# A decoder block on eight cores: the first norm's token sums taken ahead of the transposes, and the first two feed-forward chunks with one output phase

## The chip, the cores and the metric

The program runs on all 8 cores of one Trainium2 chip. Each core computes one sequence of the batch of eight; the cores exchange nothing. The metric is the device time in microseconds (us) of the slowest core. Three runs of the kernel before gave 2535.08, 2614.03 and 2851.15 us; the median is 2614.03 us.

## What is computed

Per core there are 2048 tokens of width 1024. The block is a conditioned feed-forward part, a pair of token mixers with a merge, a second feed-forward part and a last norm. The change touches the load of `x`, the first norm and both feed-forward parts:

```python
def rmsnorm(x, g):
    y = xf * lax.rsqrt(jnp.mean(xf * xf, axis=-1, keepdims=True) + EPS)
    return (y * g).astype(x.dtype)

def modulate(x, g, shift, scale):
    return rmsnorm(x, g) * (1 + scale[:, None, :]) + shift[:, None, :]

def swiglu(h, w_in, w_out):
    a, b = jnp.split(h @ w_in, 2, axis=-1)
    return (jax.nn.silu(a) * b) @ w_out

mod = (jax.nn.silu(c) @ w_cond + b_cond).reshape(B, 3, 3, D)
h = modulate(x, g_norm[0], mod[:, 0, 0], mod[:, 0, 1])
x = x + 0.5 * mod[:, 0, 2][:, None, :] * swiglu(h, w_ffn1_in, w_ffn1_out)   # D_FF = 2816
...                                                                           # mixers and merge
h = modulate(x, g_norm[2], mod[:, 2, 0], mod[:, 2, 1])
x = x + 0.5 * mod[:, 2, 2][:, None, :] * swiglu(h, w_ffn2_in, w_ffn2_out)
```

## The kernel before, in words

**Layout.** Activations lie transposed: features on the partitions, tokens along the row. `xT` is the float32 residual stream, 8 feature chunks (`dc`) of 128 by 2048 tokens; `hT` is the bf16 input of the matmuls. Tokens are handled in four blocks (`tb`) of 512. Each engine has its own instruction stream, written out by hand, and waits on semaphores.

**Start.** SyncE (SP) loads `x` as 16 tiles of 128 tokens by 1024 features into four buffers `xs`; a buffer is loaded again once TensorE (PE) has transposed it (L122, L123). After the fourth tile SP sends three small constants. TensorE transposes a tile in 8 matmuls (L160) into two banks, ScalarE (ACT) and VectorE (DVE) copy one bank each into `xT` (L168, L175), and the next tile's transposes wait for both copies. After every four tiles ScalarE squares the block's 8 chunks (L694) into two buffers and TensorE adds them over the partitions with a matrix of ones (L674, float32). That gives the sum of squares of each token in every partition. ScalarE takes the root (L704), VectorE the reciprocal (L385). After the fourth block TensorE computes the first two of nine conditioning groups (L217, 128 one-column matmuls with `wM`, which lies where `hT` will be). Then VectorE forms `x * (g * (1 + scale)) * rstd` (L399) and ScalarE adds the shift (L406), chunk by chunk through two buffers, for blocks 0 and 1. Blocks 2 and 3 get this inside the feed-forward part, after the segments (0, 1) and (1, 0).

**Feed-forward part.** The 2816 hidden features are cut into chunks `c` of 2, 4, 4, 4, 4 and 4 tiles of 128. For a chunk and a token block (a segment), TensorE computes for each tile 8 matmuls of `a` (L488) and 8 of `b` (L494), ScalarE applies silu (L543), VectorE multiplies (L553) into `actb[c % 2]`. The segments run (0,0) (0,1) (1,0) (1,1) (0,2) (0,3) (1,2) (1,3), and then block by block for chunks 2 to 5. After the segment (c, 3), for c from 1 to 4, the output phase of chunk c - 1 follows: 32 results (8 feature chunks by 4 blocks) of 2 or 4 matmuls each (L517), and VectorE adds each, times the gate, to `xT` (L562). The last output phase takes chunks 4 and 5 together. The same code serves both feed-forward parts.

**Weights.** GpSimd (POOL) issues the weight transfers, in one queue, each after the wait that frees its buffer: `wA` for the input weights (two buffers), `wB` for the output weights (two), and one buffer `wC` for the conditioning weights of the other seven groups, in 14 halves. TensorE uses a half in 32 one-column matmuls (L234) after the even blocks of each chunk and in the middle of an output phase, in the first feed-forward part alone.

The functions that the diff touches, with the profile's line numbers:

## Time and profile before

| | before |
|---|---|
| runs, us | 2535.08, 2614.03, 2851.15 |
| profiled execution: first to last instruction, slowest core | 2536.8 us |
| the eight cores in it | 2526.4 to 2536.8 us |
| TensorE busy | 2313.2 us, 91% of the span |
| VectorE, ScalarE, GpSimd busy | 1229.4, 853.5, 268.1 us |
| mean granted TensorE clock, slowest core | 0.964 |
| start until the first feed-forward matmul | 95.36 us |

The profile gives the span and no separate time for its own execution; the fastest of the runs, 2535.08 us, agrees with it. The table of stretches gives, for a stretch in us from the start, each engine's busy time with its number of instructions, then the granted clock as a share of 2.4 GHz, the DMA engines' busy share and GB/s. A timeline row gives start, duration, engine, line, operation, `out<-in`, shapes and count, and in brackets the idle time before it and what ended that.

### The profile page before, as it was taken

What the parts mean: (1) busy time and instruction counts of PE and PEld (TensorE: products, weight loads), DVE (VectorE), ACT (ScalarE), POOL (GpSimd) and SP (SyncE); (2) the same over time, 40 slices, a digit from 0 to 9 for tenths busy, and PEclk for the clock granted to TensorE, in tenths of its full rate; (3) what the DMA queues carried; (4) which work ended last, traced back from release to release, by engine and by line L of the source; (5) the groups of instructions that cost most, each with busy time, mean ns of one, the idle gap of its engine ahead of it and who ended that gap; (6) DMA issues with size and microseconds to landing.
All of it is one profiled execution on the core that took longest, in us unless ns stands there. A gap on an engine that the chain in (4) does not pass through costs nothing.

```text
span 2536.8 us, 43368 instructions; the slowest of 8 cores (2526.4 to 2536.8 us)
## 1 busy us (share of the span) xinstructions
PE 2313.2 (91%) x15216; PEld 1311.4 (52%) x15216; DVE 1229.4 (48%) x2276; ACT 853.5 (34%) x1327; POOL 268.1 (11%) x284
## 2 busy tenths in 40 slices
PE   6779999998999999878899998899997789999986
PEld 3333444443444444456666666688885334444433
DVE  1424424428466656755555554455556243444255
ACT  3420011025455555355555556111124311101122
POOL 1000000012011111111111101000013100000021
PEclk9899999999999999989999999999998899999988
DMA  9636434551014402232332304875653023320002
GB/s 216 86 47 102 69 60 74 75 76 17 1 31 63 74 20 30 30 54 33 31 33 31 34 20 60 195 176 149 168 160 80 16 34 50 51 44 7 17 18 116
DMA packets 167920, 167.88 MB, mean 66 GB/s; under 512 B 47200, under 2 KB 146528, under 8 KB 163616
## 3 DMA queue, kind: packets, MB, share of 16 engines
q0 software_dynamic: 111136, 85.01, 25.5%
q1 hardware_dynamic: 56576, 80.09, 10.7%
q8 instruction: 131, 2.15, 0.3%
q14 instruction: 77, 0.63, 0.1%
HBM read 225.96 MB, written 19.92 MB: 97 GB/s over the span
## 4 chain that ended last, share of the span: by engine, by line
PE 79%; DVE 8%; issue 4%; ACT 3%; DMA 3%; POOL 2%; SPq 0%; DVEq 0%; ACTq 0%; POOLq 0%
PE psum L517 12%; PE psum L488 11%; PE psum L494 11%; PE psum L838 9%; PE psum L835 4%; PE psum L1243 4%; PE psum L1457 4%; PE psum L1445 4%; PE psum L1226 4%; PE psum L1202 3%; PE psum L1206 2%; PE psum L1435 2%; PE psum L1473 2%; PE psum L674 1%; DVE rstd L385 1%
## 5 line engine op out<-in xcount | busy, mean ns | idle before, releaser
L488 PE MATMUL psum<-hT,wA 128*128 128x512 bf16 x1408 | 345.0, 389 | 36.9 <-ACT sa L543 28.4
L553 DVE TENSOR_TENSOR actb<-psum,sa 128x512 bf16<-128x512 f32 x176 | 121.3, 692 | 508.5 <-PE psum L494 480.5
L1282 ACT ACTIVATE d_P<-psum 128x1024 bf16<-128x1024 f32 (+1 forms) x320 | 276.3, 896 | 209.3 <-PE psum L1226 120.6
L543 ACT ACTIVATE sa<-psum 128x512 bf16<-128x512 f32 x176 | 104.5, 597 | 701.6 <-PE psum L488 701.6
L494 PE MATMUL psum<-hT,wA 128*128 128x512 bf16 x1408 | 334.9, 381 | 0.0
L517 PE MATMUL psum<-actb,wB 128*128 128x512 bf16 x1408 | 327.4, 385 | 7.2 <-DVE actb L553 2.0
L562 DVE SCALAR_TENSOR_TENSOR xT<-psum,gatef,xT 128x512 f32<-128x512 f32 x320 | 234.5, 749 | 98.7 <-PE psum L517 77.3
L488 PEld LDWEIGHTS psum<-hT,wA 128*128 128x128 bf16 x1408 | 139.2, 100 | 210.7 <-issue 54.4
L517 PEld LDWEIGHTS psum<-actb,wB 128*128 128x128 bf16 x1408 | 135.5, 99 | 196.9 <-issue 55.8
L494 PEld LDWEIGHTS psum<-hT,wA 128*128 128x128 bf16 x1408 | 138.7, 99 | 169.6 <-issue 6.1
L1243 PE MATMUL psum<-d_V,d_P 128*128 128x129 bf16 x2176 | 183.3, 226 | 26.0 <-DVE d_oall L1311 25.9
L1226 PE MATMUL psum<-d_Q,d_K 70*128 70x512 bf16 (+7 forms) x640 | 186.6, 361 | 15.3 <-ACT d_P L1282 15.3
L1243 PEld LDWEIGHTS psum<-d_V,d_P 128*128 128x128 bf16 x2176 | 150.0, 101 | 82.9 <-issue 38.6
L1015 DVE SCALAR_TENSOR_TENSOR r_R<-r_R,psum 128x512 f32<-128x512 f32 x120 | 82.0, 683 | 122.2 <-PE psum L901 122.2
L1512 ACT ACTIVATE m_s<-psum 128x256 f32<-128x256 f32 x128 | 47.9, 385 | 265.8 <-PE psum L1445 265.7
L1202 PE MATMUL psum<-hT,wB 128*128 128x512 bf16 x512 | 123.3, 385 | 13.6 <-DVE d_K L1296 10.5
L838 PE MATMUL psum<-wA,hT 128*128 128x512 bf16 x512 | 121.5, 380 | 4.2 <-ACT r_v L919 4.2
L1457 PE MATMUL psum<-m_gin,wA 128*128 128x256 bf16 x1024 | 122.2, 273 | 3.1 <-DMA m_gin<-ret_sp 3.1
L835 PE MATMUL psum<-hT,wA 128*128 128x512 bf16 x512 | 120.9, 379 | 0.0
L1457 PEld LDWEIGHTS psum<-m_gin,wA 128*128 128x128 bf16 x1024 | 99.9, 98 | 15.4 <-issue 3.8
L1530 DVE SCALAR_TENSOR_TENSOR xT<-psum,gatef,xT 128x256 f32<-128x256 f32 x256 | 102.7, 476 | 0.1
L1546 DVE TENSOR_TENSOR m_t<-psum,m_s 128x256 f32<-128x256 f32 x64 | 27.1, 424 | 134.5 <-PE psum L1457 111.2
(145 smaller groups left out, 2906.7 us busy)
## 6 DMA issues: line engine op xcount, KB each, us to landing
m_gin<-ret_sp SPq DMA_DIRECT2D x32, 1024.0 KB, 5.9
wA<-w_ffn_in POOLq DMA_DIRECT2D x20, 1024.0 KB, 15.1
wC<-w_cond POOLq DMA_DIRECT2D x14, 1024.0 KB, 9.7
m_din<-diff_sp SPq DMA_DIRECT2D x32, 384.0 KB, 3.3
wB<-w_ffn_out POOLq DMA_DIRECT2D x10, 1024.0 KB, 9.0
xs<-x SPq DMA_DIRECT2D x16, 512.0 KB, 11.1
ret_sp<-r_gst SPq DMA_DIRECT2D x32, 256.0 KB, 2.9
out<-ost SPq DMA_DIRECT2D x16, 512.0 KB, 2.8
```

The lines of the kernel that those rows point to most:

```text
L488: a = pe.matmul(pa[:, :], lhsT=wa[:, kc, ft * 128:(ft + 1) * 128], rhs=t.hT[:, kc, tsl(tb)], start=kc == 0, stop=kc == KC - 1)
L494: b = pe.matmul(pb[:, :], lhsT=wb[:, kc, ft * 128:(ft + 1) * 128], rhs=t.hT[:, kc, tsl(tb)], start=kc == 0, stop=kc == KC - 1)
L517: o = pe.matmul(po[:, :], lhsT=wo[:, ft, dc * 128:(dc + 1) * 128], rhs=t.actb[q % 2][:, ft, tsl(tb)], start=(q, ft) == terms[0], stop=(q, ...
L553: dve.tensor_tensor(out=t.actb[c % 2][:, ft, tsl(tb)], in0=t.ps[2 + n % 2][:, :], in1=t.sa[n % 2][:, :], op=ALU.mult).then_inc(s.f_act[i], 1)
L562: dve.scalar_tensor_tensor(out=t.xT[:, dc, tsl(tb)], in0=t.ps[OUT_BANK[m]][:, :], scalar=t.gatef[:, i * 8 + dc:i * 8 + dc + 1], in1=t.xT[: ...
L835: i = pe.matmul(r_bank(t, p)[:, :], lhsT=w[:, kc, cc * 128:(cc + 1) * 128], rhs=t.hT[:, kc, tsl(tb)], start=kc == 0, stop=kc == KC - 1)
L838: i = pe.matmul(r_bank(t, p)[:, :], lhsT=t.hT[:, kc, tok], rhs=(wv if part == 1 else wg)[:, kc, :], start=kc == 0, stop=kc == KC - 1)
L1202: m = pe.matmul(bank[:, :], lhsT=w[:, kc, :], rhs=t.hT[:, kc, tsl(i // 2)], start=kc == 0, stop=kc == KC - 1)
L1226: i = pe.matmul(bank[:, off:512], lhsT=t.d_K[qkv_set(h)][m][r, tsl(kt, 128)], rhs=t.d_Q[qkv_set(h)][m][r, qb * 512 + off:(qb + 1) * 512], ...
L1243: i = pe.matmul(acc(t, slot, 129), lhsT=t.d_P[g % 4][:, m, j * 128:(j + 1) * 128], rhs=t.d_V[qkv_set(h)][:, kt, 0:129], start=kt == 0 and ...
L1282: act.activation(out=t.d_P[g % 4][:, :, off:512], in_=t.psum[:, 1024 * (g % 2):1024 * (g % 2 + 1)].rearrange("p (m c) -> p m c", m=2)[:, : ...
L1457: i = pe.matmul(t.ps[4 * yc + 2][:, 0:TB], lhsT=wro[:, kc, ys], rhs=t.m_gin[k % 2][:, kc, :], start=kc == 0, stop=kc == 15)
```

## The change

The conditioning and the matmuls are computed as before; what changes is this.

1. **Sums from the tiles as loaded.** In `xs` a token is a partition, so ScalarE's Square with an accumulator gives 128 tokens' sums of squares at once (`act_x_tile`), for each tile, ahead of the copy of its transposes. The squares themselves go to a scratch buffer. SP's reload of a buffer now waits for this too.
2. **rstd on GpSimd, spread by TensorE.** Per block VectorE forms mean + eps (128x4), GpSimd raises it to the power -0.5, VectorE multiplies the unit matrix by it (128x512), one ones-matmul puts it on all partitions, and ScalarE copies it out (`xrb`). The 32 float32 ones-matmuls, 32 squares, 4 roots and 4 reciprocals of the first norm are gone, of which two reciprocals stood inside the feed-forward part.
3. **Banks.** The transposes alternate between two pairs of banks, so tile k waits for the copies of tile k - 2.
4. **x times rstd kept.** VectorE forms `xn = xT * rstd` for blocks 0 and 1 during the load, two chunks behind each of tiles 8 to 15. `xn` of block 0 lies in `wB`, that of block 1 in `actb[1]`. After the conditioning, scale and shift are one instruction a chunk: three chunks on ScalarE, five on VectorE.
5. **GpSimd's queue.** The load of `wA` for chunk 1 no longer waits for twelve tiles and stands with the first `wC` half behind `wM` and the first `wA`. The first two `wB` loads wait until block 0's `xn` is used. The halves of `wC` have other places.
6. **Output phases.** Chunks 0 and 1 share one, after (1, 3), 32 results of 6 matmuls; chunk 2's follows (3, 3) and chunk 3's (4, 3). This holds for both feed-forward parts. Each has 128 additions to `xT` instead of 160.

GpSimd's stream at the start, before (a row is an instruction, in brackets its waits; `wA_48` is the buffer of chunk 1, `wB_49` and `wB_50` those of the output weights of chunks 0 and 1):

```order
L140 DMA wM_44<-w_cond 128x8x1024
L140 DMA wM_45<-w_cond 128x8x1024
L425 DMA wA_47<-w_ffn_in 128x8x256 x2
L425 DMA wA_48<-w_ffn_in 128x8x512 [waits x_tr]
L425 DMA wA_48<-w_ffn_in 128x8x512
L245 DMA wC<-w_cond 128x8x512
L434 DMA wB_49<-w_ffn_out 128x2x1024
L434 DMA wB_50<-w_ffn_out 128x4x1024
```

and now, up to the second `wC` half:

```order
L145 DMA wM_44<-w_cond 128x8x1024
L145 DMA wM_45<-w_cond 128x8x1024
L512 DMA wA_47<-w_ffn_in 128x8x256 x2
L512 DMA wA_48<-w_ffn_in 128x8x512 x2
L336 DMA wC<-w_cond 128x8x512
L152 TENSOR_TENSOR xrs<-xvar,nhalf 128x4 [waits ones,x_var]
L152 TENSOR_TENSOR xrs<-xvar,nhalf 128x4 [waits x_var] x3
L521 DMA wB_49<-w_ffn_out 128x2x1024 [waits h_act,h_dve]
L521 DMA wB_50<-w_ffn_out 128x4x1024
```

The powers stand behind seven transfers with no wait between them, and the `wB` loads behind the powers and the use of `xn`.

GpSimd's stream in the first feed-forward part, before, from behind the constants:

```order
L425 DMA wA_47<-w_ffn_in 128x8x512 [waits f_pb0]
L425 DMA wA_47<-w_ffn_in 128x8x512
L245 DMA wC<-w_cond 128x8x512 [waits wC_done] x2
L425 DMA wA_48<-w_ffn_in 128x8x512 [waits f_pb0]
L425 DMA wA_48<-w_ffn_in 128x8x512
```

and now:

```order
L336 DMA wC<-w_cond 128x8x512 [waits wC_done]
L512 DMA wA_47<-w_ffn_in 128x8x512 [waits f_pb0]
L512 DMA wA_47<-w_ffn_in 128x8x512
L336 DMA wC<-w_cond 128x8x512 [waits wC_done]
L512 DMA wA_48<-w_ffn_in 128x8x512 [waits f_pb0]
```

The second `wC` half no longer stands behind chunk 2's input weights, which wait for the segment (0, 3).

VectorE's stream at the end of the load, now, from tile 15's copy to the first product of the feed-forward part:

```order
L191 COPY xT<-psum 128x4x128 [waits x_tr]
L197 TENSOR_SCALAR xvar<-xss 128x4 [waits n_sq0]
L233 TENSOR_TENSOR xn_102<-xT,ntmp_97 128x512 [waits x_dve,x_rb] x2
L208 TENSOR_TENSOR xdg<-id_51,xrs 128x512 [waits x_pow,x_bc]
L354 TENSOR_TENSOR modT<-psum,bcond 128x16 [waits mod_w,const0]
L341 SCALAR_TENSOR_TENSOR gs<-modT,gnorm 128x8 [waits mod]
L247 TENSOR_SCALAR hT<-xn_101,gs,modT 128x512 [waits mod,x_xn]
L247 TENSOR_SCALAR hT<-xn_101,gs,modT 128x512 [waits x_xn] x4
L247 TENSOR_SCALAR hT<-xn_102,gs,modT 128x512 [waits x_xn] x5
```

Before, the place of the last three rows was held by 16 rows of L399, each waiting for ScalarE's use of its buffer.

The diff, cut:

```diff
...
-NOUT = 5 * 32
+NOUT = 4 * 32
+OUT_GROUPS = [(0, 1), (2,), (3,), (4, 5)]
+GROUP_OF = {c: n for n, chunks in enumerate(OUT_GROUPS) for c in chunks}
+H_ACT = (1, 4, 7)
+H_DVE = (0, 2, 3, 5, 6)
...
-    return 32 * (c + 1) if c < 4 else NOUT
+    return 32 * (GROUP_OF[c] + 1)
...
@@ -120,6 +124,7 @@
     for k in range(NT):
         if k >= 4:
             sp.wait_ge(s.x_tr, 2 * (k - 3))
+            sp.wait_ge(s.n_sq[0], k - 3)
         sp.dma_start(out=t.xs[k % 4][:, :], in_=d.x[k * 128:(k + 1) * 128, :]).then_inc(s.xin[k % 4], 16)
...
     pool_ffn_in(pool, d, t, s, 0, 0)
-    pool.wait_ge(s.x_tr, 24)
     pool_ffn_in(pool, d, t, s, 0, 1)
     pool_mod_half(pool, d, t, s, 0)
+    pool.wait_ge(s.ones, 3)
+    for tb in range(NB):
+        pool.wait_ge(s.x_var, tb + 1)
+        pool.tensor_tensor(out=t.xrs[:, 4 * tb:4 * tb + 4], in0=t.xvar[:, 4 * tb:4 * tb + 4], in1=t.nhalf[:, 0:4],
+                           op=ALU.pow).then_inc(s.x_pow, 1)
+    pool.wait_ge(s.h_act, 3)
+    pool.wait_ge(s.h_dve, 5)
     pool_ffn_out(pool, d, t, s, 0, 0)
...
-def pe_x_tiles(pe, t, s, tb):
...
-def act_x_tiles(act, t, s, tb):
...
-def dve_x_tiles(dve, t, s, tb):
...
+def x_banks(t, k):
+    return (t.ps[4], t.ps[5]) if k % 2 == 0 else (t.ps[0], t.ps[1])
...
+def pe_x_tile(pe, t, s, k):
...
+    for half in range(2):
+        if k >= 2:
+            pe.wait_ge(s.x_act if half == 0 else s.x_dve, k - 1)
+        for j in range(4):
...
+        i.then_inc(s.x_tr, 1)
...
+def act_x_tile(act, t, s, k):
+    act.wait_ge(s.xin[k % 4], 16 * (k // 4 + 1))
+    if k >= 2:
+        act.wait_ge(s.n_sq[0], k - 1)
+    act.activation(out=t.sqj[k % 2][:, :], in_=t.xs[k % 4][:, :], func=AF.Square,
+                   accum_out=t.xss[:, k:k + 1]).then_inc(s.n_sq[0], 1)
+    act.wait_ge(s.x_tr, 2 * k + 1)
+    act.activation(out=t.xT[:, 0:4, k * 128:(k + 1) * 128],
+                   in_=x_banks(t, k)[0][:, :].rearrange("p (a b) -> p a b", a=4), func=AF.Copy).then_inc(s.x_act, 1)
...
+def dve_x_tile(dve, t, s, k):
+    dve.wait_ge(s.x_tr, 2 * k + 2)
+    dve.tensor_copy(out=t.xT[:, 4:8, k * 128:(k + 1) * 128],
...
+def dve_x_var(dve, t, s, tb):
+    dve.wait_ge(s.n_sq[0], 4 * tb + 4)
+    dve.tensor_scalar(out=t.xvar[:, 4 * tb:4 * tb + 4], in0=t.xss[:, 4 * tb:4 * tb + 4], scalar1=1.0 / D, scalar2=EPS,
+                      op0=ALU.mult, op1=ALU.add).then_inc(s.x_var, 1)
...
+def dve_x_diag(dve, t, s, tb):
...
+    dve.wait_ge(s.x_pow, tb + 1)
...
+    dve.tensor_tensor(out=t.xdg[:, :, :], in0=t.id32[:, :].rearrange("p (a b) -> p a b", a=1).to_broadcast([128, 4, 128]),
+                      in1=t.xrs[:, 4 * tb:4 * tb + 4].rearrange("p (a b) -> p a b", b=1).to_broadcast([128, 4, 128]),
+                      op=ALU.mult).then_inc(s.x_dg, 1)
...
+def pe_x_bcast(pe, t, s, tb):
...
+    pe.wait_ge(s.x_dg, tb + 1)
+    pe.matmul(t.ps[6][:, :], lhsT=t.ones32[:, :], rhs=t.xdg[:, :, :].rearrange("p a b -> p (a b)"), start=True,
+              stop=True).then_inc(s.x_bc, 1)
...
+def act_x_rstd(act, t, s, tb):
+    act.wait_ge(s.x_bc, tb + 1)
+    act.activation(out=t.xrb[tb][:, :], in_=t.ps[6][:, :], func=AF.Copy).then_inc(s.x_rb, 1)
...
+def dve_x_norm(dve, t, s, tb, dc):
...
+    dve.wait_ge(s.x_act if dc < 4 else s.x_dve, 4 * tb + 4)
+    dve.wait_ge(s.x_rb, tb + 1)
+    dve.tensor_tensor(out=t.xn[tb][:, dc, :], in0=t.xT[:, dc, tsl(tb)], in1=t.xrb[tb][:, :],
+                      op=ALU.mult).then_inc(s.x_xn, 1)
...
+def act_x_h(act, t, s, tb):
+    for dc in H_ACT:
+        act.wait_ge(s.x_xn, 8 * tb + dc + 1)
+        act.activation(out=t.hT[:, dc, tsl(tb)], in_=t.xn[tb][:, dc, :], func=AF.Identity, scale=t.gs[:, dc:dc + 1],
+                       bias=t.modT[:, dc:dc + 1]).then_inc(s.h_act, 1)
...
+def dve_x_h(dve, t, s, tb):
+    for dc in H_DVE:
+        dve.wait_ge(s.x_xn, 8 * tb + dc + 1)
+        dve.tensor_scalar(out=t.hT[:, dc, tsl(tb)], in0=t.xn[tb][:, dc, :], scalar1=t.gs[:, dc:dc + 1],
+                          scalar2=t.modT[:, dc:dc + 1], op0=ALU.mult, op1=ALU.add).then_inc(s.h_dve, 1)
...
+def dve_x_block(dve, t, s, tb):
...
+    for dc in range(KC):
...
+        dve.wait_ge(s.x_rb, tb + 1)
...
+        dve.scalar_tensor_tensor(out=t.ntmp[n % 2][:, :], in0=t.xT[:, dc, tsl(tb)], scalar=t.gs[:, dc:dc + 1],
+                                 in1=t.xrb[tb][:, :], op0=ALU.mult, op1=ALU.mult).then_inc(s.nT[0], 1)
...
+def act_x_block(act, t, s, tb):
...
+        act.wait_ge(s.nT[0], n + 1)
+        act.activation(out=t.hT[:, dc, tsl(tb)], in_=t.ntmp[n % 2][:, :], func=AF.Identity,
+                       bias=t.modT[:, dc:dc + 1]).then_inc(s.nA[0], 1)
...
 def pool_ffn1(pool, d, t, s):
+
+    pool_mod_half(pool, d, t, s, 1)
     pool_ffn_in(pool, d, t, s, 0, 2)
-    for c in range(1, 6):
-        pool_mod_half(pool, d, t, s, 3 * c - 2)
-        if c < 5:
-            pool_mod_half(pool, d, t, s, 3 * c - 1)
-            if c + 2 < 6:
-                pool_ffn_in(pool, d, t, s, 0, c + 2)
-            pool_mod_half(pool, d, t, s, 3 * c)
-            if c + 1 < 6:
-                pool_ffn_out(pool, d, t, s, 0, c + 1)
-        if c == 4:
-            pool_ret_in(pool, d, t, s, 0)
+    pool_mod_half(pool, d, t, s, 2)
+    pool_ffn_in(pool, d, t, s, 0, 3)
+    pool_mod_half(pool, d, t, s, 3)
+    for c in (2, 3):
+        pool_ffn_out(pool, d, t, s, 0, c)
+    pool_mod_half(pool, d, t, s, 4)
+    pool_mod_half(pool, d, t, s, 5)
+    pool_ffn_in(pool, d, t, s, 0, 4)
+    pool_mod_half(pool, d, t, s, 6)
+    pool_mod_half(pool, d, t, s, 7)
+    pool_mod_half(pool, d, t, s, 8)
+    pool_ffn_in(pool, d, t, s, 0, 5)
+    pool_ffn_out(pool, d, t, s, 0, 4)
+    for n in (9, 10, 11):
+        pool_mod_half(pool, d, t, s, n)
+    pool_ret_in(pool, d, t, s, 0)
+    pool_ffn_out(pool, d, t, s, 0, 5)
+    for n in (12, 13):
...
     wa, wb = (t.wA[ka % 2][:, q * KC * fw:(q + 1) * KC * fw].rearrange("p (k c) -> p k c", k=KC) for q in range(2))
     if tb == 0:
         pe.wait_ge(s.wA[ka % 2], landed(A_PARTS, ka))
-    if c == 0:
-        pe.wait_ge(s.nA[i], (tb + 1) * KC)
+    if c == 0 and i == 0 and tb < 2:
+        pe.wait_ge(s.h_act, 3 * (tb + 1))
+        pe.wait_ge(s.h_dve, 5 * (tb + 1))
+    elif c == 0:
+        pe.wait_ge(s.nA[i], (tb + 1 if i else tb - 1) * KC)
...
 def pe_ffn_out(pe, t, s, i, chunks, tb, dc):
-    c = chunks[0]
-    m = 32 * c + tb * KC + dc
+    m = 32 * GROUP_OF[chunks[0]] + tb * KC + dc
...
+MOD_AT = {(1, 0): 0, (1, 2): 1, (2, 0): 3, (2, 2): 4, (3, 0): 5, (3, 2): 6, (4, 0): 8, (4, 2): 9, (5, 0): 11, (5, 1): 12,
+          (5, 2): 13}
+MOD_IN_OUT = {1: 2, 3: 7, 4: 10}
...
 def pe_ffn_body(pe, t, s, i):
     for c, tb in SEG[1:]:
...
         pe_ffn_in(pe, t, s, i, c, tb)
-        if i == 0 and c and tb % 2 == 0:
-            pe_mod_half(pe, t, s, 3 * (c - 1) + tb // 2)
-        if 1 <= c < 5 and tb == 3:
+        if i == 0 and (c, tb) in MOD_AT:
+            pe_mod_half(pe, t, s, MOD_AT[c, tb])
+        if tb == 3 and c in (1, 3, 4):
+            chunks = (0, 1) if c == 1 else (c - 1,)
             for m in range(32):
-                pe_ffn_out(pe, t, s, i, (c - 1,), m // 8, m % 8)
+                pe_ffn_out(pe, t, s, i, chunks, m // 8, m % 8)
                 if i == 0 and m == 15:
-                    pe_mod_half(pe, t, s, 3 * c - 1)
+                    pe_mod_half(pe, t, s, MOD_IN_OUT[c])
...
 def pe_start(pe, t, s):
     pe.wait_ge(s.id32, 16)
-    for tb in range(NB):
-        pe_x_tiles(pe, t, s, tb)
-        for j in range(KC):
-            if j == 0 and tb >= 2:
-                pe.wait_ge(s.n_sd[0], tb - 1)
-            elif j == 0 and tb == 0:
-                pe.wait_ge(s.ones, 3)
-            pe.wait_ge(s.n_sq[0], 8 * tb + j + 1)
-            pe.matmul(stat_bank(t, 0, tb)[:, :], lhsT=t.ones32[:, :], rhs=t.sq[j % 2][:, :], start=j == 0,
-                      stop=j == KC - 1).then_inc(s.n_mm[0], 1)
+    for k in range(NT):
+        pe_x_tile(pe, t, s, k)
+        if k in (5, 9, 13):
+            pe_x_bcast(pe, t, s, k // 4 - 1)
+    pe_x_bcast(pe, t, s, 3)
     pe_mod0(pe, t, s)
     pe_ffn_in(pe, t, s, 0, 0, 0)
...
 def act_start(act, t, s):
-    for tb in range(NB):
-        act_x_tiles(act, t, s, tb)
-        if tb == 0:
+    for k in range(NT):
+        act_x_tile(act, t, s, k)
+        if k == 3:
             act.wait_ge(s.const0, 3 * 16)
...
-    act_norm_sd0(act, t, s, 3)
-    act.wait_ge(s.mod, 1)
-    act_norm_block(act, t, s, 0, 0)
-    act_norm_block(act, t, s, 0, 1)
+        if k in (6, 10, 14):
+            act_x_rstd(act, t, s, k // 4 - 1)
+    act_x_rstd(act, t, s, 3)
+    act.wait_ge(s.mod, 2)
+    act_x_h(act, t, s, 0)
+    act_x_h(act, t, s, 1)
     act_ffn_in(act, t, s, 0, 0, 0)
...
-def act_norm_sd0(act, t, s, tb):
...
 def dve_start(dve, t, s):
...
-    for tb in range(NB):
-        dve_x_tiles(dve, t, s, tb)
-        if tb >= 2:
-            dve_norm_rstd(dve, t, s, 0, tb - 2)
+    for k in range(NT):
+        dve_x_tile(dve, t, s, k)
+        if k % 4 == 0 and k:
+            dve_x_diag(dve, t, s, k // 4 - 1)
+        if k % 4 == 3:
+            dve_x_var(dve, t, s, k // 4)
+        if 8 <= k:
+            for dc in (2 * (k % 4), 2 * (k % 4) + 1):
+                dve_x_norm(dve, t, s, k // 4 - 2, dc)
+    dve_x_diag(dve, t, s, 3)
     dve_mod0(dve, t, s)
-    dve_norm_block(dve, t, s, 0, 0)
-    dve_norm_block(dve, t, s, 0, 1)
+    dve_x_h(dve, t, s, 0)
+    dve_x_h(dve, t, s, 1)
...
+    x = Arena(nc, A, A + 16384)
...
-    x = Arena(nc, A + 8192, A + 16384)
-    t.rstd0 = t.rstd + [x(f"rstd0{k}", [128, 512], F32) for k in range(2)]
+    t.sqj = [nc.alloc_sbuf_tensor_at(f"sqj{k}", [128, D], BF16, offset=N + 2048 * k) for k in range(2)]
+    t.xdg = nc.alloc_sbuf_tensor_at("xdg", [128, 4, 128], F32, offset=C - 2048)
+    t.xrb = t.ntmp + t.rstd
+    t.xn = [nc.alloc_sbuf_tensor_at(f"xn{k}", [128, KC, 512], F32, offset=at) for k, at in enumerate((t.wB0, A + 16384))]
...
```

## Rows read from the trace of the kernel before

**Rows 1.** The page's first line, and a stretch of the first feed-forward part.

```profile
span 2536.8 us, 43368 instructions; the slowest of 8 cores (2526.4 to 2536.8 us)
...
320.00:340.00 20.00, 20.00 (x122) 9.50 (x121) 3.52 (x6) 3.59 (x6) 0.89 (x1) 1.00 0.60 99
```

**Rows 2.** Timelines of TensorE and, in one row, VectorE, 0 to 97 us.

```profile
6.71 1.94 PE L160 MATMUL psum<-id,xs 128*128 128x128 f32 x8 [6.71 <-DMA xs<-x]
...
16.57 1.94 PE L160 MATMUL psum<-id,xs 128*128 128x128 f32 x8 [1.58 <-DMA xs<-x]
...
82.03 2.92 PE L217 MATMUL psum<-c_bf,wM 128*128 128x1 bf16 x111
...
87.56 1.42 DVE L399 SCALAR_TENSOR_TENSOR ntmp<-xT,gs,rstd 128x512 f32<-128x512 f32 x2
...
95.36 3.57 PE L488 MATMUL psum<-hT,wA 128*128 128x512 bf16 x8 [8.55 <-ACT hT L406]
```

**Rows 3.** Transfers: KB each, us from issue to landing; x tiles 4 and 7, wM's second, wA's first.

```profile
xs<-x SPq DMA_DIRECT2D x1, 512.0 KB, 17.3
...
xs<-x SPq DMA_DIRECT2D x1, 512.0 KB, 17.8
...
wM<-w_cond POOLq DMA_DIRECT2D x1, 2048.0 KB, 48.5
wA<-w_ffn_in POOLq DMA_DIRECT2D x1, 512.0 KB, 52.1
```

**Rows 4.** GpSimd's DMA queue, 10 to 20 us, then 50 to 60: packets, MB, share.

```profile
q0 software_dynamic: 560, 1.15, 75.2%
...
q0 software_dynamic: 1866, 0.95, 77.6%
```

**Rows 5.** Groups by line and shape, whole program: busy us, mean ns of one.

```profile
L1282 ACT ACTIVATE d_P<-psum 128x1024 bf16<-128x1024 f32 x224 | 221.2, 1024 | 156.9 <-PE psum L1226 120.6 <-PE psum L1229 21.7 <-PE psum L1243 13.5
...
L385 DVE RECIPROCAL rstd<-rstd 128x512 f32<-128x512 f32 x16 | 53.5, 3346 | 7.3 <-ACT rstd L378 7.3
...
L1322 DVE TENSOR_TENSOR d_oall<-d_o 128x512 f32<-128x512 f32 x32 | 22.1, 692 | 3.3
...
L186 DVE TENSOR_SCALAR sublnB<-sublnB 128x128 f32<-128x128 f32 x1 | 0.2, 217 | 0.0
```

**Rows 6.** The ones-matmul at the start, GpSimd's power in the mixers: ns min/median/max.

```profile
L674 PE MATMUL psum<-sq,ones x64: 592/593/1193, 23.9 to 81.6; 128*128 128x512 f32 x64
...
L805 POOL TENSOR_TENSOR r_mv<-r_mv,nhalf x64: 548/753/766, 655.8 to 1084.5; 128x1 f32<-128x1 f32 x64
```

**Rows 7.** TensorE's timeline, 124 to 197 us: the three stalls.

```profile
124.07 3.57 PE L488 MATMUL psum<-hT,wA 128*128 128x512 bf16 x8 [5.28 <-ACT sa L543]
...
145.18 3.44 PE L488 MATMUL psum<-hT,wA 128*128 128x512 bf16 x8 [4.48 <-ACT sa L543]
148.45 1.89 PE L494 MATMUL psum<-hT,wA 128*128 128x512 bf16 x8
...
192.55 0.99 PE L234 MATMUL psum<-c_bf,wC 128*128 128x1 bf16 x32 [11.13 <-DMA wC<-w_cond]
193.40 3.22 PE L488 MATMUL psum<-hT,wA 128*128 128x512 bf16 x8
```

**Rows 8.** GpSimd's timeline, 168 to 200 us; and the page's line on wC's transfers.

```profile
169.92 0.90 POOL L245 DMA_DIRECT2D wC<-w_cond  x1
...
wC<-w_cond POOLq DMA_DIRECT2D x14, 1024.0 KB, 9.7
```

**Rows 9.** TensorE's timeline: output phases of chunks 0, 1, and 0 of the second part.

```profile
211.17 8.49 PE L517 MATMUL psum<-actb,wB 128*128 128x512 bf16 x26 [1.16 <-DVE xT L562]
...
220.30 10.09 PE L517 MATMUL psum<-actb,wB 128*128 128x512 bf16 x32
...
301.70 13.97 PE L517 MATMUL psum<-actb,wB 128*128 128x512 bf16 x64
...
2079.61 19.02 PE L517 MATMUL psum<-actb,wB 128*128 128x512 bf16 x58 [0.38 <-DVE xT L562]
```

More of the change, by code:

```diff
@@ new lines, in pe_x_bcast @@
+def pe_x_bcast(pe, t, s, tb):
+    if tb == 0:
+        pe.wait_ge(s.ones, 3)
+    else:
+        pe.wait_ge(s.x_rb, tb)
+    pe.wait_ge(s.x_dg, tb + 1)
[9 more added lines that the diff above has]
+                      op=ALU.mult).then_inc(s.x_xn, 1)
```

82 lines of the change are left out of this document (32 added, 50 removed).

## The prediction

> **What bounds the kernel now.** I read the page first, then the table of stretches, then the timelines of TensorE where it is not full. The span is 2536.8 us, and from about 200 us on a stretch of the first feed-forward part has TensorE busy for all its 20 us at a granted clock of 1.00 [rows 1]. There only fewer or better packed matmuls would help, and the change removes no matmul there. What it can win lies in four kinds of places: the start before the first feed-forward matmul at 95.36 us [rows 2], two stalls behind a norm block, a stall on a weight transfer [rows 7], and the output phases of chunk 0, whose matmuls do not follow each other at full rate [rows 9]. I take them in that order. My sum is against the profiled span; the fastest of the three runs shown agrees with it within 2 us, and their median is 3% above both.
>
> **The start: when does x arrive?** Before, tiles 0 to 3 were transposed as they landed, at 6.71 to 16.57 us, 3.3 us apart [rows 2]. Tile 4 was issued when tile 0 was transposed (6.71 + 1.94 = 8.65) and took 17.3 us, so it landed at 26.0; tile 7, issued at 18.5, took 17.8 and landed at 36.3 [rows 2, 3]. So tiles land 3.4 us apart while GpSimd's queue is full, with a gap of 9.5 where three small constants pass. The queue's own row explains the pace: 560 packets in 10 us on 16 engines at 75.2% are 0.215 us for a 2 KB packet [rows 4]. A tile is 8 packets of 4 KB per engine, and 3.35 / 8 = 0.42 leaves 0.20 for each of these: the two queues take turns. After 36 us the kernel before asked too late: ScalarE and TensorE were busy with squares and ones-matmuls. Now a tile costs ScalarE a 1024-wide square (a 1024-wide activation took 1.02 [rows 5]) and a half as wide copy, at most 2.0 us. VectorE has a copy, two products and, on every fourth tile, the unit-matrix product, at 0.69 each [rows 5], 2.1 to 2.8 us; TensorE has 1.94. All are under 3.35, so the transfers set the pace. Tile 4 lands at 26.0, tile 12 at 26.0 + 8 x 3.35 = 52.8. By then wM is through (it landed at 2.6 + 48.5 = 51.1 before [rows 3]; I take 53), and behind it comes the first wA in 512-byte packets of 0.776 x 160 / 1866 = 0.067 us [rows 4]. Tiles 13 to 15 then need 8 x 0.267 = 2.1 each: **x is in at 59.2**. Ends: 62.9 if the pace stays 3.35 throughout, 57 if the last tiles meet an empty queue (1.6 each).
>
> That tiles take turns with wM packet by packet fits rows 3 and 4. The Trainium skill (DMA: Bandwidth & Descriptors, Queues, rings and completion order) says that an engine drains a whole packet, typically 9 to 17 descriptors, of one queue before it turns to the other. By that rule 17 short descriptors of wA would pass for 8 of x, and the last three tiles would cost 8 x 0.20 + 17 x 0.067 = 2.7 each: the sum would be 1.8 us worse, within my range.
>
> **From the last tile to the first matmul.** Transposes 1.94 [rows 2]; VectorE's copy 0.69, the mean 0.2, two products 1.4, the unit-matrix product 0.69 [rows 5]; the ones-matmul 1.19, its slowest so far, as TensorE is nearly idle now [rows 6]; conditioning matmuls and their additions 87.56 - 82.03 = 5.5 [rows 2]. The power (0.75 [rows 6]) runs beside the two products. Then block 0: five scale-and-shift on VectorE. No row shows one of 512; 0.22 for 128 columns is the lower end, 0.69 for two inputs of 512 the upper [rows 5]. I take 0.45, nearer to the row of the same kind of operation, thus 2.3; ScalarE's three 512-wide ones are under 1.02 each and beside it. Sum 13.9: the first feed-forward matmul stands at 59.2 + 13.9 plus about 0.9 of hand-overs = **74**, against 95.4: **21.4 us**. Ends: 15.3 (62.9, 0.69 each, 1.2 more) and 24 (57).
>
> Does a weight become the wait? The first wA needs 128 packets per engine, 24 pass beside the tiles, 104 x 0.067 = 7.0 put it at 66, and up to 72 short packets of SP's late constants per engine at 71. That is under 74. The second wA, 2 MB, begins then; 1 MB takes 9.7 with its issue [rows 8], so it lands at 85 to 90; segment (1,0) begins at 74 + 8 x 1.75 + 2.5 for the slow clock of the first groups = 90.5. It is covered, but closely. The first `wB` loads, now behind block 0's use of `xn`, land before 110, for an output phase after 175.
>
> The power and the products read SBUF at once. In the mixers the same power took 0.55 to 0.77 us [rows 6]. The Trainium skill (SBUF — State Buffer, Who interferes with whom) says that a VectorE instruction with two SBUF inputs and a GpSimd one that reads SBUF shut each other out for a whole instruction. By that rule the last power would start 0.7 late and the sum be 0.7 us worse; the spread of that row is of this size.
>
> **The two stalls behind a norm block.** TensorE stood 5.28 and 4.48 us for a silu that was queued on ScalarE behind the block's 8 additions [rows 7]. VectorE began each block with a reciprocal of 3.35 [rows 5], plus a hand-over of 0.17; now neither is there, and the rest is the same. So 3.5 each goes, 1.8 and 1.0 stay: **7.0**. What is late next is the same silu. Behind the stalls 8 matmuls took 3.57 and 3.44 instead of 1.89 [rows 7]: the clock had fallen to its lower level. Behind 1.16 us of idle 26 matmuls took 8.49 [rows 9], with no such sign. I count it as regained, **3.2**; its other end is 0.
>
> **The stall on wC.** TensorE waited 11.13 us for the second half [rows 7], which GpSimd issued at 169.92, behind chunk 2's wA [rows 8]. Now it is issued once the first half is used, 60 us before its use. Gain 11.1, and 3.22 - 1.89 = 1.3 for the clock: **12.4**. The tightest halves are now the last, wanted one segment (14 us) after their issue, against 9.7 to land [rows 8]: nothing.
>
> **The output phases.** At full rate a matmul takes 13.97 / 64 = 0.218 [rows 9]. In chunk 0's phase 26 took 8.49 behind a wait of 1.16, and 32 took 10.09: 2.8 + 1.2 + 3.1 = 7.1 over full rate. In the second part 58 took 19.02 with 0.38 of wait: 6.8. These were results of 2 matmuls, 0.44 us of TensorE against VectorE's addition. Six matmuls are 1.31, so VectorE has time to spare, as it had for chunk 1's four with no wait [rows 9]. **13.9**, ends 12 and 14. The matmuls stay the same number; 64 additions less on VectorE are worth nothing by themselves.
>
> Sum: 21.4 + 7.0 + 3.2 + 12.4 + 13.9 = 57.9, so 2536.8 - 57.9 = **2479**. All low ends give 15.3 + 7.0 + 11.1 + 12 = 45 (2491), all high ones 61 (2476).
>
> **Rivals.**
> - *The start wins less.* If x keeps meeting a full queue, or the first or second wA lands last (they stand in one queue behind 4 MB), the first segments wait for weights instead of x. For it: DMA is busy all through this time. Against: rows 3 and 4 give the packets' order. A start gain of 8 to 14 gives 2486 to 2492, 1.8 to 2.0% faster. Chance 0.2.
> - *GpSimd's transfers hold the powers.* Seven transfers stand before the first power; if GpSimd stops until wM has landed (51 us), VectorE waits in tile 4's turn with the copies queued behind, x stops at about tile 7, and the remaining tiles land by 51 + 8 x 2.1 + 5 = 73. First matmul 88: 14 us lost, 2493. Against: before, it issued transfers one behind the other at 0.9 us each [rows 8]. Chance 0.06.
> - *A new wait for wC or wA in the first feed-forward part*, where GpSimd's order is new and strict: one of 10 us gives 2489. Chance 0.07.
> - *Slower than before.* The feed-forward parts are packed closer, with no pause between 74 and some 550 us; if the granted clock then falls, all is lost. Each part holds about 380 us of matmuls; 58 us over 760 is reached when the mean there falls from 1.00 to 0.93, and 0.9 gives 2563. Against: 1.00 in a stretch busy throughout [rows 1]. Chance 0.04.
>
> **How the numbers follow.** The forecast, 2479, has 0.63; its own range is 2470 to 2492. The range goes up to 2508, taking in the first three rivals and a run-to-run spread of 0.3%, and down to 2467. 2% is 50.7 us, about what a measurement here can tell from no change. The forecast's case is over it in nine of ten: 0.57; the rivals on the same side add 0.04: faster 0.61. Within 2%: 0.36. Slower by over 2% is the last rival's worse half: 0.03.
>
> **What would show it.** In the profile after: x's last transposes at about 59 us and the first feed-forward matmul at 74; after 80 us two idle times of 1 to 2 us before silu, with the next 8 matmuls at 1.9; no wait for wC; the shared phase of 192 matmuls in 42 us plus a half of wC; no wait on `xT` in it. I am wrong if a DMA is the releaser in front of the first or the fifth pair of matmul groups, or if the last tile is later than 63.

## The result, and the profile after

The changed kernel took 2483.24 us in its profiled execution, which is also the median of five. Taken side by side with the kernel before, it takes 0.978 of its time, with a 95% interval of 0.9764 to 0.9797. That is 2.2%, some 56 us. Two repeats of the same kernel gave 0.9776 [0.976, 0.9791] and 0.9773 [0.9759, 0.9787], with medians of 2480.77 and 2479.69. Executions of both kernels come in two states, and the 2614.03 us shown before belong to the slower one, in which the cores of a die show a lower granted clock, so all ratios and executions compared here are of the fast one, and the profiled 2536.8 us [rows 1] is the base.

The forecast was 2479 us, 57.9 us less. The span fell by 55.1. The page of the changed kernel, its first lines:

```profile
span 2481.7 us, 43054 instructions; the slowest of 8 cores (2470.5 to 2481.7 us)
...
PE 2278.2 (92%) x15160; PEld 1312.2 (53%) x15160; DVE 1178.9 (48%) x2226; ACT 841.6 (34%) x1315; POOL 273.9 (11%) x288
```

Where the time came from is read off rows that both programs have, by how much earlier each starts, on the slowest core of each (core 3 before, core 5 after):

| place in the program | before, us | after, us | gained so far |
|---|---|---|---|
| first feed-forward matmul | 95.36 | 76.75 | 18.6 |
| first wait in the last output phase, part 1 | 544.10 | 494.47 | 49.6 |
| last ones-matmul of the next norm | 608.75 | 560.80 | 47.95 |
| start of the mixers | 615.7 | 567.8 | 47.9 |
| their end, second feed-forward part | 1610.1 | 1562.7 | 47.4 |
| last output phase, part 2 | 2403.54 | 2349.86 | 53.7 |
| end of the span | 2536.8 | 2481.7 | 55.1 |

In the median of the eight cores the first feed-forward matmul stood at 94.6 before and 75.1 after, 19.5 earlier. A third of the gain stands at the first feed-forward matmul, 31.0 come in the rest of the first feed-forward part, about 6 in the second up to its last output phase, nothing between. One line of the table goes the wrong way, by 1.7 us, and the last one gains 1.4 where nothing was changed; both are taken up near the end.

**The start.** TensorE's timeline of the changed kernel, from tile 12 on (start, us, engine, line, operation, count, idle before and who ended it); it answers to [rows 2]:

```profile
54.12 1.94 PE L173 MATMUL psum<-id,xs 128*128 128x128 f32 x8 [2.00 <-DMA xs<-x]
57.51 1.94 PE L173 MATMUL psum<-id,xs 128*128 128x128 f32 x8 [1.44 <-DMA xs<-x]
59.24 1.92 PE L220 MATMUL psum<-xdg,ones 128*128 128x512 f32 x2
60.94 3.04 PE L173 MATMUL psum<-id,xs 128*128 128x128 f32 x16
68.00 2.04 PE L220 MATMUL psum<-xdg,ones 128*128 128x512 f32 x2 [4.02 <-DVE xdg L208]
69.84 3.60 PE L308 MATMUL psum<-c_bf,wM 128*128 128x1 bf16 x128
76.75 3.57 PE L588 MATMUL psum<-hT,wA 128*128 128x512 bf16 x8 [3.32 <-DVE hT L247]
```

TensorE waited for `x`, not for a neighbour engine, up to tile 13. Tiles 14 and 15 found it busy instead: the ones-matmul of block 2 stands ahead of them, and the two tiles are transposed in one row of 16. Tile 15 had landed at 60.35 (issued at 52.25, 8.1 to landing), its transposes ended at 63.98. What VectorE did then:

```profile
64.77 0.68 DVE L191 COPY xT<-psum 128x512 f32<-128x512 f32 x1
65.37 0.16 DVE L197 TENSOR_SCALAR xvar<-xss 128x4 f32<-128x4 f32 x1
65.44 1.29 DVE L233 TENSOR_TENSOR xn<-xT,ntmp 128x512 f32<-128x512 f32 x2
67.16 0.69 DVE L208 TENSOR_TENSOR xdg<-id,xrs 128x512 f32<-128x512 f32 x1 [0.44 <-POOL xrs L152]
73.61 0.17 DVE L354 TENSOR_TENSOR modT<-psum,bcond 128x16 f32<-128x16 f32 x1 [5.76 <-PE psum L308]
```

The scale-and-shifts that follow begin at 74.24; ten of them take 4.65, 0.465 each, so the five of block 0 end at about 76.56.

**The stalls and the output phase.** TensorE again, the rows that answer to [rows 7, 9]:

```profile
101.12 1.89 PE L588 MATMUL psum<-hT,wA 128*128 128x512 bf16 x8 [1.74 <-ACT sa L648]
...
116.84 1.89 PE L588 MATMUL psum<-hT,wA 128*128 128x512 bf16 x8 [0.95 <-ACT sa L648]
...
151.37 0.94 PE L325 MATMUL psum<-c_bf,wC 128*128 128x1 bf16 x32
...
165.98 20.88 PE L616 MATMUL psum<-actb,wB 128*128 128x512 bf16 x96
186.70 0.94 PE L325 MATMUL psum<-c_bf,wC 128*128 128x1 bf16 x32
187.51 20.88 PE L616 MATMUL psum<-actb,wB 128*128 128x512 bf16 x96
```

The two stalls are 1.74 and 0.95 us, from 5.28 and 4.48; the 8 matmuls behind each take 1.89 instead of 3.57 and 3.44, and so they do on all eight cores; the half of `wC` at 151.37 has no wait where 11.13 stood; and the shared phase runs its 192 matmuls at 0.2175 each, with no wait for `xT`.

### The profile page after: what moved, and what is told of

Same layout as the page of the kernel before. It is cut to its first block, busy times and chain, and to the rows that moved or that the text cites. A ratio compares the mean times of both kernels' runs of the same rounds, so it can differ in the third digit from the quotient of the medians.

```text
span 2481.7 us, 43054 instructions; the slowest of 8 cores (2470.5 to 2481.7 us)
## 1 busy us (share of the span) xinstructions
PE 2278.2 (92%) x15160; PEld 1312.2 (53%) x15160; DVE 1178.9 (48%) x2226; ACT 841.6 (34%) x1315; POOL 273.9 (11%) x288
## 4 chain that ended last, share of the span: by engine, by line
PE 80%; DVE 8%; issue 3%; ACT 3%; DMA 3%; POOL 2%; DVEq 0%; SPq 0%; POOLq 0%; ACTq 0%
PE psum L616 12%; PE psum L588 12%; PE psum L594 12%; PE psum L930 9%; PE psum L927 4%; PE psum L1335 4%; PE psum L1537 4%; PE psum L1318 4%; PE psum L1549 4%; PE psum L1294 4%; PE psum L1298 2%; PE psum L1527 2%; PE psum L1565 2%; DMA xs<-x 2%; PE psum L993 1%
## 5 line engine op out<-in xcount | busy, mean ns | idle before, releaser
L588 PE MATMUL psum<-hT,wA 128*128 128x512 bf16 x1408 | 340.6, 386 | 24.7 <-ACT sa L648 21.4
L616 PE MATMUL psum<-actb,wB 128*128 128x512 bf16 x1408 | 319.2, 386 | 2.0 <-DVE actb L658 2.0
L667 DVE SCALAR_TENSOR_TENSOR xT<-psum,gatef,xT 128x512 f32<-128x512 f32 x256 | 191.7, 750 | 127.6 <-PE psum L616 114.0
L1604 ACT ACTIVATE m_s<-psum 128x256 f32<-128x256 f32 x128 | 47.9, 385 | 265.5 <-PE psum L1537 265.5
L897 POOL TENSOR_TENSOR r_mv<-r_mv,nhalf 128x1 f32<-128x1 f32 x64 | 47.3, 739 | 397.2 <-DVE r_mv L1122 397.2
```

The source lines that it names most:

```text
L588: a = pe.matmul(pa[:, :], lhsT=wa[:, kc, ft * 128:(ft + 1) * 128], rhs=t.hT[:, kc, tsl(tb)], start=kc == 0, stop=kc == KC - 1)
L616: o = pe.matmul(po[:, :], lhsT=wo[:, ft, dc * 128:(dc + 1) * 128], rhs=t.actb[q % 2][:, ft, tsl(tb)], start=(q, ft) == terms[0], stop=(q, ...
L667: dve.scalar_tensor_tensor(out=t.xT[:, dc, tsl(tb)], in0=t.ps[OUT_BANK[m]][:, :], scalar=t.gatef[:, i * 8 + dc:i * 8 + dc + 1], in1=t.xT[: ...
```

## The experiments

The theory is the sum of the prediction: four separate places, each of which keeps its gain to the end. The rivals: the gains overlap, or one of them hides another; and for the start, that the transfers bound it, or that the chain behind the last tile does.

### One part at a time

**b1_out** is the kernel before with the shared output phase, and with GpSimd's order of the change except that the second half of `wC` stays behind chunk 2's input weights:

```
-NOUT = 5 * 32
+NOUT = 4 * 32
+OUT_GROUPS = [(0, 1), (2,), (3,), (4, 5)]
...
-        if 1 <= c < 5 and tb == 3:
+        if tb == 3 and c in (1, 3, 4):
+            chunks = (0, 1) if c == 1 else (c - 1,)
```

> The kernel before with the shared output phase of chunks 0 and 1 alone, in both feed-forward parts (the start, the reciprocals and the late second wC half stay as before). Theory that the parts add up: 14 us less than before (7 in each part; time ratio 0.9945), the wait of about 11 us for wC is still there, and the shared phase takes 42 us in place of 21.7 + 28.4. Rival, the phase's gain is given back (VectorE's later additions, or the strict GpSimd order with a new wait): under 7 us, with a new idle row of TensorE in the first feed-forward part.

0.995 [0.9928, 0.9973], 2527.24 in the profiled execution, span 2525.7. TensorE's rows:

```profile
193.15 1.00 PE L236 MATMUL psum<-c_bf,wC 128*128 128x1 bf16 x32 [12.09 <-DMA wC<-w_cond]
...
210.28 20.88 PE L528 MATMUL psum<-actb,wB 128*128 128x512 bf16 x96
...
231.80 20.88 PE L528 MATMUL psum<-actb,wB 128*128 128x512 bf16 x96
...
2073.79 41.60 PE L528 MATMUL psum<-actb,wB 128*128 128x512 bf16 x192
```

The wait for `wC` is still there, as it should be, and both output phases are full. The ratio is worth 13 us, with 7 to 18 in the interval, and the spans differ by 11.1; the forecast term was 13.9.

**b2_wc** is the kernel before with the second half of `wC` issued ahead of chunk 2's input weights:

```
 def pool_ffn1(pool, d, t, s):
+    pool_mod_half(pool, d, t, s, 1)
     pool_ffn_in(pool, d, t, s, 0, 2)
     for c in range(1, 6):
-        pool_mod_half(pool, d, t, s, 3 * c - 2)
+        if c > 1:
+            pool_mod_half(pool, d, t, s, 3 * c - 2)
```

> The kernel before with one swap in GpSimd's order: the second wC half is issued ahead of chunk 2's input weights. Theory that the stall was the order alone: the wait of 11.1 us is gone and the clock does not fall behind it, 12.4 us less (ratio 0.995). Rival, the transfer engines are short at this point and the wait moves to chunk 2's weights: under 4 us.

Two of its five executions can be compared, 2523.22 and 2523.23, with eight of the kernel before from 2535.66 to 2552.39, 2539.2 in the median: 16 us less, 12 at the least, and too few for an interval. The wait is gone and nothing takes its place. The first output phase begins at 195.66, and in the kernel before (second fence) at 208.55:

```profile
181.04 0.94 PE L234 MATMUL psum<-c_bf,wC 128*128 128x1 bf16 x32
...
195.66 1.46 PE L519 MATMUL psum<-actb,wB 128*128 128x512 bf16 x6
```

```profile
208.55 1.46 PE L517 MATMUL psum<-actb,wB 128*128 128x512 bf16 x6
```

That is 12.9 earlier, against 12.4 forecast. The two slowest cores did not start alike (first feed-forward matmul at 96.66 here, 95.36 before); in the median of the eight cores the phase begins at 194.3 instead of 207.1, 12.8 earlier, of which 0.7 was there at the first feed-forward matmul.

**b3_start** is the changed start and norm, with the output phases and GpSimd's order in the first feed-forward part as before:

```
-OUT_GROUPS = [(0, 1), (2,), (3,), (4, 5)]
...
-        if tb == 3 and c in (1, 3, 4):
+        if 1 <= c < 5 and tb == 3:
```

> The start and the norm of blocks 2 and 3 as changed, with the output phases and GpSimd's order in the first feed-forward part as before. Theory that the three parts of the change add up: first feed-forward matmul at 74 to 77 us, stalls of 1.7 and 1.0 us, the wait for the second wC half back (11 us), and 29 to 30 us less than before (ratio 0.988 to 0.9885), which with 13 for the output phases alone and 12.6 for the wC half alone gives the 55 of the whole change. Rival, part of the start's gain is given back at the wC half, whose transfer is waited for: under 24 us.

0.9867 [0.9851, 0.9882], median 2503.79, span 2504.2: 34 us, 30 to 38, somewhat more than the 29 to 30 expected. TensorE, on the slowest core:

```profile
75.98 3.57 PE L576 MATMUL psum<-hT,wA 128*128 128x512 bf16 x8 [3.33 <-DVE hT L245]
...
100.31 1.89 PE L576 MATMUL psum<-hT,wA 128*128 128x512 bf16 x8 [1.74 <-ACT sa L630]
...
161.56 0.99 PE L323 MATMUL psum<-c_bf,wC 128*128 128x1 bf16 x32 [10.85 <-DMA wC<-w_cond]
```

The wait for `wC` moved 31 us earlier with everything else and kept its size: it comes from an issue that TensorE's own progress releases, so no gain at the start could hide it. The three parts give 34 + 13 + 12.9 = 60, the whole 56 to 57: they add, within their intervals of 4 and 5 to 6 us to either side, and a rival in which one part hides more of another than these intervals allow is out.

### What sets the start

**a1_spread** puts block 2's ones-matmul behind tile 15, so that the last two tiles find TensorE free:

```
-        if k in (5, 9, 13):
-            pe_x_bcast(pe, t, s, k // 4 - 1)
+        if k in (5, 9, 15):
+            pe_x_bcast(pe, t, s, min(k // 4 - 1, 2))
```

> The changed kernel with the ones-matmul of block 2 moved from behind tile 13 to behind tile 15. In the changed kernel the last two tiles landed at 58.7 and 60.4 us and were transposed back to back from 60.9 on, behind that matmul. Theory that TensorE was behind by then: the last transposes end 1.7 us earlier, at about 62.3, and the first feed-forward matmul stands at about 75.1 in place of 76.75. Rival, the landing of the last tile sets the chain: the first feed-forward matmul within 0.5 us of 76.75.

```profile
62.24 1.07 PE L173 MATMUL psum<-id,xs 128*128 128x128 f32 x8 [0.99 <-DMA xs<-x]
```

One execution, 2481.3 us. The last tile was transposed as soon as it landed, but on this core it landed at 61.9; the transposes ended at 63.3 instead of 63.98, and the first feed-forward matmul stood at 76.59, no earlier (median of the eight cores 75.8, against 75.1). The late landing is not the edit's: the transposes of tile 11 already began at 52.33 instead of 51.06, ahead of the first instruction that the edit moves. From the landing to the first feed-forward matmul this core took 14.65, against 16.4 on the same core of the changed kernel, which fits the 1.7 expected. Over the eight cores, however, that stretch has the same median in both executions, 14.5. So the row of 16 cost its 1.7 us at most on the profiled core, and the edit gains nothing on the middle one.

**a2_late_w** holds all of GpSimd's early weight transfers back until its second power, so that the first eight tiles have the DMA engines to themselves:

```
...
+        if tb == 1:
+            for g in range(2):
+                v = t.wM[g][:, :].rearrange("p (k c) -> p k c", k=KC)
+                pool.dma_start(out=v, in_=rows(d.wcond[:, g * D:(g + 1) * D], KC)).then_inc(s.wM[g], 16)
+            pool_ffn_in(pool, d, t, s, 0, 0)
+            pool_ffn_in(pool, d, t, s, 0, 1)
+            pool_mod_half(pool, d, t, s, 0)
```

> The changed kernel with all of GpSimd's early weight transfers moved behind the second power, so that x has the DMA engines to itself until tile 8 or so. Theory that x and the weights take turns packet by packet: tiles 4 to 8 land 1.6 to 2.3 us apart in place of 3.4, x tile 8 is transposed before 30 us, and the weights then land about 25 us later than they did, so that the first feed-forward matmul is 5 to 15 us later than 76.75. Rival, x is paced by its own queue and its four buffers: tiles still 3.3 us apart.

TensorE at tile 3, then at the end of the start:

```profile
13.25 1.06 PE L174 MATMUL psum<-id,xs 128*128 128x128 f32 x8 [0.31 <-DMA xs<-x]
...
54.26 1.84 PE L309 MATMUL psum<-c_bf,wM 128*128 128x1 bf16 x64 [2.93 <-DMA wM<-w_cond]
...
69.75 1.84 PE L309 MATMUL psum<-c_bf,wM 128*128 128x1 bf16 x64 [13.64 <-DMA wM<-w_cond]
...
76.45 3.42 PE L589 MATMUL psum<-hT,wA 128*128 128x512 bf16 x8 [4.86 <-DVE hT L248]
```

Tiles 2 to 4 were transposed at 11.87, 13.25 and 15.19, 1.4 to 1.9 us apart, against 3.3 in [rows 2]: the pace of a tile is indeed about halved by the other queue. `x` was through at about 45 us, 15 earlier, and then TensorE stood 13.64 us for `wM`. The first feed-forward matmul began at 76.45, as in the changed kernel (77.1 in the median of the cores, against 75.1), not 5 to 15 us later as expected. So with `x` 15 us early nothing is won: `x`, `wM` and the first `wA` have to be in together (the two parts of the first `wA` landed at 72.0 and 76.1 here, and at 65.4 and 71.2 in the changed kernel; on one of the eight cores TensorE waited for it), and the order among them only changes which one is late.

**a5_pow** moves the last unit-matrix product ahead of the last two products, so that GpSimd's power runs beside an idle VectorE:

```
+        if k == 15:
+            dve_x_diag(dve, t, s, 3)
         if 8 <= k:
...
-    dve_x_diag(dve, t, s, 3)
```

> The changed kernel with the last unit-matrix product ahead of the last two products x times rstd, so that VectorE is idle while GpSimd forms the last power. In the changed kernel the powers took 1.03 and 1.01 us beside an idle VectorE and 1.31 twice beside products with two SBUF inputs. Theory that they shut each other out: the last power takes 1.0 here and the first feed-forward matmul is 0.3 to 0.5 us earlier than 76.75. Rival, 1.31 has another cause: still 1.3 for the last one.

GpSimd's last power, and what waited for it on VectorE:

```profile
64.25 1.01 POOL L152 TENSOR_TENSOR xrs<-xvar,nhalf 128x4 f32<-128x4 f32 x1 [8.48 <-DVE xvar L197]
```

```profile
65.43 0.69 DVE L208 TENSOR_TENSOR xdg<-id,xrs 128x512 f32<-128x512 f32 x1 [1.32 <-POOL xrs L152]
```

In the changed kernel (second row of the next fence; the first is its first power, beside an idle VectorE) and in a repeat of it, **a0_again** (last fence), the last power ran beside VectorE's products. Of the repeat was expected:

> The changed kernel once more, on the chip and beside the runs of the next three. Both theories: 2480 to 2484 us, first feed-forward matmul at 76 to 77.5 us; x is in at 60 to 62.

```profile
20.54 1.03 POOL L152 TENSOR_TENSOR xrs<-xvar,nhalf 128x4 f32<-128x4 f32 x1 [12.67 <-DVE xvar L197]
...
65.68 1.31 POOL L152 TENSOR_TENSOR xrs<-xvar,nhalf 128x4 f32<-128x4 f32 x1 [11.22 <-DVE xvar L197]
```

```profile
63.37 1.92 POOL L152 TENSOR_TENSOR xrs<-xvar,nhalf 128x4 f32<-128x4 f32 x1 [8.31 <-DVE xvar L197]
```

1.01 and 1.03 us beside an idle VectorE, 1.31 and 1.92 beside products that read two inputs from SBUF: 0.3 to 0.9 us more. The Trainium skill (SBUF — State Buffer, Who interferes with whom) says that a VectorE instruction with two inputs in SBUF contends with a GpSimd one that reads SBUF. These rows agree as far as GpSimd goes; VectorE's two products took 1.29 beside the power and 1.29 in a5_pow without it. That the edit gains the 0.3 to 0.5 us expected is not shown: the one execution took 2479.07, its first feed-forward matmul at 74.0 in the median of the cores, as in the repeat.

### A better version

Three changes of order shorten the chain behind the last tile. **a3_early** does the conditioning matmuls of group 0 behind tile 8 and of group 1 behind tile 12, while TensorE waits for `x`, has block 2's ones-matmul behind tile 15, and makes block 0's `hT` before the last unit-matrix product, which it does not need:

```
+        if k in (8, 12):
+            pe_mod0(pe, t, s, (k // 12,))
...
+        if k == 13:
+            dve_mod0(dve, t, s)
+    dve_x_h(dve, t, s, 0)
     dve_x_diag(dve, t, s, 3)
-    dve_mod0(dve, t, s)
-    dve_x_h(dve, t, s, 0)
```

> The changed kernel with the conditioning matmuls among the tiles (group 0 behind tile 8, group 1 behind tile 12, where wM is in), the ones-matmul of block 2 behind tile 15, and on VectorE and ScalarE block 0's scale and shift ahead of the last unit-matrix product and the last copy of rstd. Theory that the chain behind the last tile is what sets the start (last square, power, unit-matrix product, ones-matmul, conditioning, h: 13 us): of it 5 us remain beside others and the first feed-forward matmul stands at 71.5 us, as the first wA lands at 71.2; 5 us less time. Rival, the transfers set it: 74 us or later, released by a DMA, under 3 us less.

0.9762 [0.9741, 0.9782], beside 0.9776 for the changed kernel in the same set: 3.6 us, less than the intervals tell apart. The first feed-forward matmul stands at 72.7 in the median of the cores, only 1.3 to 2.4 us earlier than in the changed kernel's three profiles, and on the slowest core it is not earlier at all:

```profile
76.79 3.57 PE L589 MATMUL psum<-hT,wA 128*128 128x512 bf16 x8 [4.21 <-DMA wA<-w_ffn_in]
```

With the chain shortened, the weight is what comes last there and on two more of the eight cores; on four it is ScalarE's `hT`. The rival that the prediction gave as "the first wA lands last" begins to hold. **a4_consts** takes six later constants of SP's queue out of its way, behind `hT` of block 0:

```
+    sp.wait_ge(s.h_dve, 5)
     for dst, src in ((t.lamb[:, :], d.lam.partition_broadcast(128)),
```

> The same with SP's six later constants sent only when block 0's h is done. Theory that they take turns with the first wA packet for packet: wA is in about 4 us earlier, at 67, and the first feed-forward matmul stands at 69 to 70, 7 us less time than the changed kernel. Rival, wA does not wait for them: within 0.7 us of the version without this edit.

The transfers of the first `wA` (median us from issue to landing of its two parts), and TensorE:

```profile
wA<-w_ffn_in POOLq DMA_DIRECT2D x2, 512.0 KB, 58.9
```

```profile
69.47 3.47 PE L590 MATMUL psum<-hT,wA 128*128 128x512 bf16 x8
```

58.9 against 68.0 in a3_early and 64.6 in a0_again, and the first matmul at 70.5 in the median of the cores, with no wait for a weight: 3.5 to 4.6 us earlier than the changed kernel. The ratio was 0.9754 [0.9733, 0.9775]. What holds it now is the last ones-matmul, which stands ahead of it and waits 6.31 us for the last unit-matrix product, though block 0's matmuls need neither; that order was not tried otherwise. To see whether these us arrive at the end, the two were run again.

> The changed kernel in five rounds, beside the next. Both theories: ratio 0.9775 to the kernel before, as measured twice.

> The version with the early conditioning matmuls and the late constants, in five rounds, whose first feed-forward matmul stood at a median over the cores of 70.5 us against 74.0 of the changed kernel in the same set. Theory that the start's gain reaches the end: 4 to 6 us under the changed kernel, ratio about 0.9755. Rival, it is given back later (next wA or wC is waited for): ratio within 0.0007 of the changed kernel's.

The changed kernel gave 0.9773 [0.9759, 0.9787], median 2479.69; a4 0.9756 [0.9742, 0.977], median 2475.3. The intervals overlap, as each also holds the scatter of the kernel before. Set beside each other directly, every execution of a4 lies below every one of the changed kernel in the same set: 2474.41 to 2475.55 against 2477.87 to 2482.76, and 2472.45 to 2478.68 against 2478.96 to 2480.5. The means differ by 5.4 and 4.3 us, about what its start gains, so the start's gain reaches the end.

## Why the prediction was right, and where it was not

The time came out near the forecast, 2483 and later 2480 against 2479, with 55.1 us of the 57.9 from the profiled span, and the mechanisms are those of its sum. Two steps failed: the base, to which the prediction gave no term, and the size of the start's term. By its steps:

- **The base.** The prediction summed from 2536.8 us and saw that the shown median, 2614.03, is 3% above it, but put these 77 us at nothing without a reason. Against that median its 2479 is 5.2% less; the change measured 2.2%. The 77 us are no work of the kernel: its profiled span, in which every instruction runs, is 2536.8. Counted from there, the measured 55 to 56 us are just above the 50.7 that the prediction took for 2%.
- **The stalls** (7.0 and 3.2 for the clock): 7.1 and 3.2. That an idle of 1.74 us left the next 8 matmuls at full rate goes beyond the wait of 1.16 from which the prediction had drawn it.
- **The stall on wC** (12.4): 12.9 by itself in b2_wc, and no new wait for `wC` or `wA` in GpSimd's new order. That rival is out.
- **The output phases** (7.1 and 6.8): 192 matmuls at full rate, 13 us by itself in b1_out (7 to 18). From the mixers' end to the last output phase the ledger shows 6.3.
- **No fall of the clock** over the packed parts: TensorE's matmuls stand at 1.89 per 8 and 20.88 per 96, which is the higher level throughout. The slower rival is out, except for a small form of it, below.
- **GpSimd's transfers don't hold the powers**: the first power ran at 20.54, with `wM` still on its way until 54.4. That rival is out.
- **The start** (21.4) was the mis-sized term of the sum: 18.6 on the profiled core, 19.5 from median to median of the eight cores (94.6 to 75.1) and 20.6 in the two repeats (74.0), inside the ends given. Of the missing 2.8, 1.15 are the landing of `x`, 60.35 instead of 59.2: tile 12 came at 53.8 instead of 52.8, and the last three tiles took 6.5 us against 6.4 forecast; over the eight cores of three profiles they took 5.3 to 7.5, 6.5 in the median. By the whole-packet rule (the Trainium skill, DMA: Bandwidth & Descriptors, Queues, rings and completion order) they would, by the prediction's estimate, have taken 8.1; the measured pace is close to that of two queues that take turns descriptor by descriptor, as the prediction had read it from [rows 3, 4].

The other 1.6 are in the step "from the last tile to the first matmul", 16.4 instead of 14.8 on the profiled core. The prediction took tile 15 to find TensorE free; it found tile 14 and a ones-matmul ahead of it, and the transposes ended 3.6 us after the landing instead of 1.94 (+1.7). VectorE's copy came another 0.8 later, behind the copy and the products of tile 14. The power did not run within the two products: priced at 0.75 from a row of 128x1, it took 1.31 on 128x4 and left VectorE idle for 0.44, in the repeat 1.92 and 1.04; the products, 1.2 instead of 1.4, made up part of it. The last ones-matmul took 1.84, not 1.19 (+0.65): the trace counts a float32 matmul of this kind as two rows, 64 rows for 32 instructions in [rows 6], and 1193 ns was half of one. Against that the conditioning took 4.4, not 5.5 (−1.1); [rows 2] had in it an idle of 1.3 for nothing that the profile names. The hand-overs were 0.5 less. The unknown price, a scale-and-shift of 512 on VectorE, was taken at 0.45 and measured at 0.465.

The jam belongs to the profiled core. On the eight cores of this profile and of two repeats the last tile landed at 59.2 to 62.2, 60.1 in the median, and the step from there took 13.3 to 16.4, 14.2 in the median, below the 14.8 of the forecast. So errors of the steps cancelled in part, and a start at the forecast 74 in the repeats owes something to luck.

What the prediction left open is what bounds the start after the change. It had the weights arrive just in time, at 71 at the latest, and kept "the first wA lands last" as a rival. a2_late_w and a3_early show how near the two are: in the changed kernel the first `wA` is in at 71.2 and the chain behind `x` ends at 76.75, in a3_early the weight landed at about 76.5 on one core. The distance is no larger than what the landing varies by from core to core, and shortening the chain alone won 1.3 to 2.4 us where the chain and SP's constants together won 3.5 to 4.6.
